# Split token tiles 1040 and 1088 bytes apart instead of 1024

## The diff under test

The high tiles get 4 float32 elements (16 bytes) of padding each and the low tiles 16 (64 bytes). So tile k of tokens_hi starts 1040 k bytes behind the tensor's start in each partition, and tile k of tokens_lo 1088 k bytes. The ring buffers `raw`, `whi` and `wlo` are allocated ahead of both and stay where they were. tokens_lo moves back by 256 bytes, and everything allocated after it (y, ahi, alo, the attention buffers) by 256 + 1024 = 1280 bytes, two and a half times 512.

```diff
+STEP_HI, STEP_LO = 4, 16
...
-        halves = (sb("tokens_hi", [P, KT, SEQ], F32R), sb("tokens_lo", [P, KT, SEQ], F32R))
+        halves = (sb("tokens_hi", [P, KT, SEQ + STEP_HI], F32R)[:, :, 0:SEQ],
+                  sb("tokens_lo", [P, KT, SEQ + STEP_LO], F32R)[:, :, 0:SEQ])
```

## The program it belongs to

```python
def hybrid_layer(x, c, positions, w_mod, ..., w_in, w_out, ...):      # twice
    ...
    h = rms_norm(x, g_pre) * (1.0 + scale[:, None, :]) + shift[:, None, :]
    proj = h @ w_in                                # 256 x 2048 @ 2048 x 5648
    ...                                            # three mixers -> y
    out = y @ w_out                                # 2048 x 2048
    return x + gate[:, None, :] * rms_norm(out, g_post)

def hybrid_layer_2(x, pos, w_in, ..., w_up_a, w_up_b, w_out, ln_g, ln_b):   # twice
    h = jnp.einsum('bsd,dc->bsc', x, w_in)         # 2048 x 16396
    ...                                            # two attentions -> out_a, out_b
    up_a = jnp.einsum('bsw,wd->bsd', out_a * jax.nn.silu(za), w_up_a)   # 1536 x 2048
    up_b = jnp.einsum('bsw,wd->bsd', out_b * jax.nn.silu(zb), w_up_b)
    ...
    y = jnp.einsum('bsd,de->bse', g_a * up_a + g_b * up_b, w_out)
    return layer_norm(DEEPNORM_ALPHA * x + y, ln_g, ln_b)
```

## The kernel as it stood

| | |
|---|---|
| time, median of 3 | 2835.25 us (2835.03 to 2836.83) |
| the profiled execution, its time | 2833.49 us |
| its span | 2831.8 us |
| TensorE matmul busy | 2790.4 us, 99% |
| TensorE weight loads busy (beside matmuls) | 2281.6 us, 81% |
| VectorE, ScalarE busy | 63%, 49% |
| matmuls of split products on tokens_hi and tokens_lo | 9,600 (3x2304, 3x800, 3x64, 3x32) |
| matmuls of split products on ahi and alo | 1,152 |
| mean granted TensorE clock | 0.994 of full speed |

### Profiler output for the unedited kernel

The page is one execution under the profiler, slowest core; times in us unless marked ns, Lnnn a source line. Parts: engine busy times, 40 slices in busy tenths (PEclk is TensorE's granted clock), DMA queues, the critical chain, the costliest instruction groups (busy, mean ns, idle before and its releaser), DMA issues.

```text
span 2831.8 us, 35968 instructions
## 1 busy us (share of the span) xinstructions
PE 2790.4 (99%) x13445; PEld 2281.6 (81%) x13445; DVE 1776.3 (63%) x2196; ACT 1374.2 (49%) x1825; POOL 40.4 (1%) x77
## 2 busy tenths in 40 slices
PE   8999999999999999999999999999999999999998
PEld 5578887888888888888888888888888888888886
DVE  7789999778756555554544556665555545445565
ACT  3255646556544544544554544445445445545443
POOL 0000010000000000000000000000000000000000
PEclk8999999999999999999999999999999999999999
DMA  9986898865655455565455556455455654555554
GB/s 398 418 306 234 287 336 312 294 220 187 227 170 184 168 173 177 198 204 192 171 178 176 178 192 224 169 186 172 175 174 200 202 193 171 176 179 176 197 209 149
DMA packets 160184, 603.85 MB, mean 213 GB/s; under 512 B 18472, under 2 KB 18768, under 8 KB 154656
## 3 DMA queue, kind: packets, MB, share of 16 engines
q1 hardware_dynamic: 155376, 583.08, 58.4%
q0 software_dynamic: 4656, 18.65, 2.1%
HBM read 599.51 MB, written 2.14 MB: 212 GB/s over the span
## 4 chain that ended last, share of the span: by engine, by line
PE 89%; DMA 4%; DVE 4%; ACT 1%; issue 1%; SPq 0%; DVEq 0%; ACTq 0%
PE acc L784 65%; PE acc L2380 16%; DMA raw<-in_w 3%; PE psT L730 2%; DVE wlo L1790 1%; PE psS L763 1%; PE psS L753 1%; DMA scr<-in_w_early 1%; PE psS L2380 1%; PE psS L2346 1%; DMA mraw<-in_w_early 1%; PE psT L736 1%; PE psT L2303 1%; PE psS L2365 0%; DVE raw L1825 0%
## 5 line engine op out<-in xcount | busy, mean ns | idle before, releaser
L430 DVE TENSOR_TENSOR wlo<-raw,whi 128x1024 fp32r<-128x1024 f32 x670 | 819.9, 1225 | 857.1 <-ACT whi L322 855.4
L322 ACT ACTIVATE whi<-raw 128x1024 fp32r<-128x1024 f32 x670 | 709.1, 1059 | 992.4 <-PE acc L784 975.0
L784 PE MATMUL acc<-whi,tokens_hi 128*128 128x512 f32 x2304 | 637.3, 398 | 0.5 <-DVE tokens_lo L279 0.3
L784 PE MATMUL acc<-whi,tokens_lo 128*128 128x512 f32 x2304 | 618.6, 390 | 0.0
L784 PE MATMUL acc<-wlo,tokens_hi 128*128 128x512 f32 x2304 | 618.5, 389 | 0.0
L784 PEld LDWEIGHTS acc<-whi,tokens_lo 128*128 128x128 f32 x2304 | 432.4, 188 | 92.2
L784 PEld LDWEIGHTS acc<-wlo,tokens_hi 128*128 128x128 f32 x2304 | 432.5, 188 | 91.4
L784 PEld LDWEIGHTS acc<-whi,tokens_hi 128*128 128x128 f32 x2304 | 422.1, 188 | 82.4 <-DVE tokens_lo L279 0.9
L1489 ACT ACTIVATE whi<-raw 128x1024 fp32r<-128x1024 f32 x160 | 168.9, 1058 | 197.8 <-PE acc L2380 114.7
L1790 DVE TENSOR_TENSOR wlo<-raw,whi 128x1024 fp32r<-128x1024 f32 x160 | 195.3, 1223 | 81.8 <-ACT whi L1489 81.0
L2380 PE MATMUL acc<-whi,tokens_hi 128*128 128x512 f32 x800 | 226.3, 403 | 2.0 <-DVE tokens_lo L1899 1.2
(11 more groups left out here) (356 smaller groups left out, 2213.8 us busy)
## 6 DMA issues: line engine op xcount, KB each, us to landing
raw<-in_w SPq DMA_DIRECT2D x838, 512.0 KB, 3.4
raw<-in_w_late SPq DMA_DIRECT2D x80, 512.0 KB, 5.1
mraw<-in_w SPq DMA_DIRECT2D x64, 512.0 KB, 4.7
mraw<-in_w_late SPq DMA_DIRECT2D x48, 512.0 KB, 5.0
y<-in_w_early SPq DMA_DIRECT2D x12, 1024.0 KB, 15.5
mraw<-in_w_early SPq DMA_DIRECT2D x7, 1024.0 KB, 15.0
scr<-in_w_early SPq DMA_DIRECT2D x7, 1024.0 KB, 14.9
sgl<-in_w_early SPq DMA_DIRECT2D x6, 1024.0 KB, 15.1
```

Source lines behind the costliest of these rows:

```text
L322: act.activation(whi[:, n % SLOTS, :], raw[:, n % SLOTS, :], ACT.Copy).then_inc(s_hi, 1)
L430: dve.tensor_tensor(wlo[:, n % SLOTS, :], raw[:, n % SLOTS, :], whi[:, n % SLOTS, :].bitcast(F32), ALU.subtract).then_inc(s_lo, 1)
L784: m = pe.matmul(acc[c % 2][:, tb, :], a[:, kk, tb * P:(tb + 1) * P], b[:, n % SLOTS, k * CW:(k + 1) * CW], start=(kk == 0 and q == 0), sto ...
```

## A guess before measuring

TensorE, busy 99% of the span, was taken to bound the kernel nearly everywhere. About 9,600 split products times zero in the likeliest case, with nothing added by ScalarE and VectorE writes, gave 2834 us, range 2774 to 2860.

## Timing with the edit

New time over old: 1.0121, so slower.

| | before | after |
|---|---|---|
| time, median of 4 | 2835.94 us | 2868.89 us (2868.23 to 2871.91) |
| ratio | | 1.0121, 95% interval 1.0105 to 1.0137 |
| span of the profiled execution | 2831.8 us | 2867.7 us |
| weight loads busy | 2281.6 us | 2284.1 us |
| VectorE, ScalarE busy | 1776.3, 1374.2 us | 1777.6, 1374.2 us |

The account below looks back on a forecast made before the run.

Parts of the forecast that it names:

- TensorE bounds the kernel where the change acts: Split products on the token tiles: TensorE busy 99% of the span, waiting 0.5 us or less before the three large groups.
- the 32 cycles lost to each exchange of the stationary tile: Split products: 544 cycles for 512 columns, about 32 cycles (13.3 ns) lost per change of stationary tile, looking like a fixed price.
- 9,600 products times zero: About 9,600 split products on the token tiles, times zero in the likeliest case; each cycle a matmul would be 4.0 us.
- the term put at zero: The change's effect on the about 9,600 split products on the token tiles, zero in the likeliest case; within 0.2%: chance 0.39.
- ahi and alo, the stationary tiles of two other products, lie elsewhere and have the same pace: Products on ahi and alo: 389 ns a matmul and 188 ns a weight load, taken to look like a fixed price.
- the loss depends on how the reads meet: Plain float32 passes: about 266 cycles for 256, only 10 lost, with the moving tile read at half the pace.
- a shifted phase might free half of the 32 cycles: Token-tile split products: 64 us would go, giving 2771 us; faster by over 0.2% had chance 0.35.
- a tile off the 512-byte multiple needs more reads: Token-tile weight loads: 4 to 6 cycles more each, giving 2855 us; slower by over 0.2% had chance 0.26.

## Looking back

### Why the prediction was wrong

The change made the kernel 33 us slower (2868.89 against 2835.94 us, ratio 1.0121); the forecast was no change, 2834 us, with a range up to 2860.

- **The main cause.** A stationary tile is in phase when it starts at the same address as the moving tile, modulo 256 bytes. Weight loads of tiles out of phase hold up the matmuls that run beside and behind them. Before, every stationary tile was in phase and matmuls of a regular stretch followed each other at 226.7 ns; after, 15 of the 16 high and 12 of the 16 low token tiles are out of phase and the pace is 231.8 ns (averaged over the whole trace, 227.6 and 231.8). By the page the mean matmul is 4.0 ns longer for 6,912 products and 3.3 ns for 2,400, together 36 us, as much as the growth of the span. With the strides left alone and both token tensors moved by 64 bytes the kernel took 2884.1 us, at 233.3 ns a matmul; with the moving tiles moved by the same 64 bytes too it took 2837.8 us, at 227.0 ns. So neither the padding nor the place of the stationary tile costs, but the phase between the two operands.
- **That TensorE bounds the kernel where the change acts** held. There is no slack: the matmuls start 4.3 ns further apart on average, some 38 us in all, and the span of the profiled execution grows by 36 (the median time by 33).
- **That the 32 cycles lost to each exchange of the stationary tile are a fixed price, so that the sum is 9,600 products times zero.** This is the step that failed. The 32 cycles are what is left when the phases agree. Out of phase, 16 more come on top when all token tiles start 64 bytes off: 560 cycles for a matmul, against 544. Under the change itself it is 12 more in a regular stretch, and the term put at zero was worth some 38 us.
- **That ahi and alo, the stationary tiles of two other products, lie elsewhere and have the same pace.** True and no evidence. They lay at other addresses, but at the same phase. The forecast said that all tiles started at one phase of 512 bytes, and then still gave zero the most weight. After the change they stand at 256 bytes and still run at 389 ns; at 32 bytes they took 396 ns.
- **That the loss depends on how the reads meet**, read from the plain float32 passes that lost 10 cycles and not 32, pointed the right way. It was used for a gain: a shifted phase might free half of the 32 cycles, 2771 us, which even lies 3 us under the stated range, and a gain had a higher chance (0.35) than a loss (0.26). No constant phase that was tried went below 226.7 ns: constant 32, 64 and 128 bytes gave 233.2, 233.3 and 232.9 ns.
- **That a tile off the 512-byte multiple needs more reads, 4 to 6 cycles a load, 2855 us**, the strongest way to the other side, had the side right and both mechanism and size wrong. The tile's own place doesn't matter once the moving tile shifts with it, a start at 256 modulo 512 costs nothing, and the price is 12 cycles on average in regular stretches.
- **Why the sum isn't simple.** Loads off the phase disturb several matmuls behind them. With the high tiles alone 1040 bytes apart the kernel took 2867.6 us, with the low tiles alone 1088 bytes apart 2862.9 us, against 2833.4 us: 34 and 30 us, where the two together cost 33. Priced load by load, two thirds and a third of 33 would have been 22 and 11.

How the two reads get into each other's way inside the chip, and why a disturbed pace lasts beyond the load that caused it, stays open; the runs show the dependence and not the circuit.

### What to carry to other kernels

When TensorE is the bound and each matmul loads its own stationary tile, try starting stationary and moving tiles at the same phase modulo 256 bytes (shown here for float32r products of 128x128 by 512 columns alone), and check the strides between tiles as well as the starts of tensors; 32 bytes off cost 3% of a 227 ns matmul here. An insertion of a small buffer in front of one operand is enough to lose it, so look at the pace from start to start, and not at busy shares, which stayed at 99%. If all rows of a profile share a property, they say nothing about what that property costs.

### What the runs showed of the hardware that was not expected

- The pace of float32r matmuls of 512 columns depends on where the stationary tiles loaded meanwhile start against the moving tiles: 544 cycles from start to start in phase, 560 at 64 bytes off.
- The period is 256 bytes: tiles at 256 modulo 512 ran at 389 ns a matmul, as at 0, and tiles at 256 and 320 bytes gave the same durations, position by position, as tiles at 0 and 64.
- The sign matters. With the moving tiles 64 bytes later and the stationary ones (ahi, alo) in their old place the matmuls started 228.9 ns apart on average; with the stationary tiles 64 bytes later and the moving ones in their old place, 233.3 ns.
- A start that isn't on the phase is allowed and slow. The Trainium skill, page "SBUF — State Buffer", section "Operand start alignment", lets a float32 operand start at any multiple of 4 bytes and says that this rule is about legality, not speed. The starts tried here, at multiples of 16 bytes, were all allowed, at a price of up to 2% of the kernel (2890.4 us with all tiles of tokens, ahi and alo 32 bytes off).
